# The second and fourth weight sums of a down product, on GpSimd instead of VectorE

### What is the reference?

```python
h2 = rmsnorm(x, pre_norm_mlp[l])
y = jnp.square(jax.nn.relu(h2 @ w_up[l])) @ w_down[l]
x = x + rmsnorm(y, post_norm_mlp[l])
```

### What does the change do?

`second` and `fourth`, the same subtractions of the same tiles, are taken out of VectorE's program and put into GpSimd's, with semaphores of their own. In each quarter GpSimd now makes both `second`, queues the two accumulating DMAs, and makes both `fourth`. `second` waits for `third` and the arrival of `d`; `fourth` waits for VectorE's `lo` of the `b` piece. The rounding by ScalarE and the second load of `d` wait for the new semaphores.

```diff
                     elif n in SUMMED:
-                        e.wait_ge(*to("sc", q, SUMMED[n], jj))
+                        e.wait_ge(*(to("sc", q, "s3", jj) if n == 4 else to("sp2" if n == 2 else "sp4", q, jj)))
...
-            def second(q, jj):
-
-                e.wait_ge(*arrived("d", jj, q))
-                e.wait_ge(*to("sc", q, "s3", jj))
-                e.tensor_tensor(slot("d", jj), slot("d", jj), slot("c", jj), ALU.subtract).then_inc(*up("sc", q, "s2", jj))
-
-            def fourth(q, jj):
-
-                e.wait_ge(*to("lo", piece(q, 1, jj)))
-                e.tensor_tensor(slot("b", jj), slot("b", jj), slot("d", jj), ALU.subtract).then_inc(*up("sc", q, "s4", jj))
-
...
                     if n in (0, 1):
                         third(q, n)
-                    if n in (2, 3):
-                        second(q, n - 2)
...
-                    if (q, n) == (0, 1):
-                        second(0, 1)
-                    if n in (2, 4):
-                        fourth(q, n // 2 - 1)
...
+            def second(q, jj):
+
+                e.wait_ge(*arrived("d", jj, q))
+                e.wait_ge(*to("sc", q, "s3", jj))
+                e.tensor_tensor(slot("d", jj), slot("d", jj), slot("c", jj), ALU.subtract).then_inc(*up("sp2", q, jj))
+
+            def fourth(q, jj):
+
+                e.wait_ge(*to("lo", piece(q, 1, jj)))
+                e.wait_ge(*to("sp2", q, jj))
+                e.tensor_tensor(slot("b", jj), slot("b", jj), slot("d", jj), ALU.subtract).then_inc(*up("sp4", q, jj))
+
             for q in range(4):
                 for jj in range(2):
-                    e.wait_ge(*to("sc", q, "s2", jj))
+                    second(q, jj)
+                for jj in range(2):
+                    e.wait_ge(*to("sp2", q, jj))
                     e.wait_ge(*to("lo", piece(q, 0, jj)))
                     e.dma_start(slot("a", jj), slot("d", jj), accum_op=ALU.add).then_inc(semaphore(f"sum_a{jj}"), 16)
+                for jj in range(2):
+                    fourth(q, jj)
...
-                    e.wait_ge(*to("sc", q, "s4", jj))
+                    e.wait_ge(*to("sp4", q, jj))
                     load_down("d", jj, q, 1)
```

### Where does the old version spend its time?

How to read it: one execution, slowest core, us unless ns; L and a number is a source line. 1 busy time by engine, 2 the same in 40 slices (tenths; PEclk the granted TensorE clock), 3 DMA queues, 4 the chain that set the end, 5 groups by cost and what they waited for, 6 DMA issues and landing times.

```text
span 928.3 us, 13427 instructions
## 1 busy us (share of the span) xinstructions
PE 919.0 (99%) x5050; PEld 750.9 (81%) x5050; DVE 657.3 (71%) x1163; ACT 483.0 (52%) x880; POOL 113.8 (12%) x122
## 2 busy tenths in 40 slices
PE   9999999999999999999999999999999999999997
PEld 8778777777898777777777889988888888888886
DVE  7668759888749787766564751879556857775787
ACT  6455346355555355644543324578646435634554
POOL 2003202431040001100000213000000000000015
PEclk9999999999999999999999999999999999999999
DMA  7322112112232411212212355433633453363245
GB/s 252 96 87 68 47 47 80 58 46 80 91 114 88 168 46 55 77 54 78 65 50 69 114 181 182 159 91 90 225 100 95 146 160 100 82 203 115 68 100 151
DMA packets 28048, 97.01 MB, mean 104 GB/s; under 512 B 3280, under 2 KB 4240, under 8 KB 27728
## 3 DMA queue, kind: packets, MB, share of 16 engines
q1 hardware_dynamic: 24864, 85.04, 28.2%
q0 software_dynamic: 2544, 6.62, 3.9%
q10 hardware_dynamic: 576, 4.49, 1.3%
HBM read 85.65 MB, written 4.19 MB: 97 GB/s over the span
## 4 chain that ended last, share of the span: by engine, by line
PE 85%; DVE 9%; ACT 3%; issue 2%; DVEq 0%; ACTq 0%
PE PB L446 13%; PE PB L448 12%; PE PB L447 12%; PE PB L1046 5%; PE PB L1047 5%; PE PB L1048 5%; PE PB L653 4%; PE PB L690 3%; PE PB L668 2%; DVE wl L1559 2%; PE PB L893 2%; PE PB L894 2%; PE PB L895 2%; PE PB L491 2%; PE PB L487 2%
## 5 line engine op out<-in xcount | busy, mean ns | idle before, releaser
L446 PE MATMUL PB<-hh,wh 128*128 128x512 f32 x576 | 234.9, 408 | 0.0
L448 PE MATMUL PB<-hh,wl 128*128 128x512 f32 x576 | 224.7, 390 | 0.0
L447 PE MATMUL PB<-hl,wh 128*128 128x512 f32 x576 | 224.5, 390 | 0.0
L1559 DVE TENSOR_TENSOR wl<-raw,wh 128x1024 fp32r<-128x1024 f32 (+2 forms) x114 | 143.1, 1255 | 70.4 <-ACT wh L1071 70.1
L1071 ACT ACTIVATE wh<-raw 128x1024 fp32r<-128x1024 f32 (+2 forms) x114 | 116.4, 1025 | 71.2 <-PE PB L491 14.0
L446 PEld LDWEIGHTS PB<-hh,wh 128*128 128x128 f32 x576 | 108.1, 188 | 28.1 <-issue 6.2
L448 PEld LDWEIGHTS PB<-hh,wl 128*128 128x128 f32 x576 | 108.1, 188 | 23.3
L447 PEld LDWEIGHTS PB<-hl,wh 128*128 128x128 f32 x576 | 108.3, 188 | 22.7 <-issue 1.9
L1238 ACT ACTIVATE S<-S,sm 128x256 f32<-128x256 f32 (+3 forms) x96 | 50.6, 529 | 105.0 <-DVE sm L1662 80.7
L1071 ACT ACTIVATE wh<-AR 128x1024 fp32r<-128x1024 f32 x56 | 59.0, 1057 | 53.0 <-PE PB L1048 51.0
L1559 DVE TENSOR_TENSOR wl<-AR,wh 128x1024 fp32r<-128x1024 f32 x56 | 68.0, 1221 | 17.6 <-ACT wh L1071 17.4
(11 more groups left out here) (400 smaller groups left out, 1825.6 us busy)
## 6 DMA issues: line engine op xcount, KB each, us to landing
AR<-in_dn SPq DMA_DIRECT2D x40, 512.0 KB, 4.4
raw<-in_upe SPq DMA_DIRECT2D x28, 512.0 KB, 3.5
raw<-in_w2g SPq DMA_DIRECT2D x16, 512.0 KB, 3.4
raw<-in_w1e SPq DMA_DIRECT2D x10, 512.0 KB, 3.4
raw<-in_w1q SPq DMA_DIRECT2D x8, 512.0 KB, 3.5
raw<-in_woab SPq DMA_DIRECT2D x8, 512.0 KB, 3.5
AR<-AR POOLq DMA_DIRECT2D x8, 512.0 KB, 4.5
raw<-in_w2e SPq DMA_DIRECT2D x5, 512.0 KB, 4.3
```

The source lines that it names most:

```text
L446: e.matmul(bank[:], a[:, col(k)], xa[:, k, :], start=k == 0, stop=False)
L447: e.matmul(bank[:], a[:, col(k)], xb[:, k, :], start=False, stop=False)
L448: i = e.matmul(bank[:], b[:, col(k)], xa[:, k, :], start=False, stop=k == 7)
L1559: e.tensor_tensor(wl[c % 3][:, 0:n], raw_of(c), wh[c % 3][:, 0:n].bitcast(F32), ALU.subtract).then_inc(*up("lo", c))
```

### What were the times without the change?

| | |
|---|---|
| median of 3 runs | 929.79 us (929.73 to 930.12) |
| span of the profiled execution (its own time is not recorded apart from the span) | 928.3 us |
| TensorE (PE) busy | 919.0 us, 99% |
| VectorE (DVE) busy | 657.3 us, 71% |
| ScalarE (ACT) busy | 483.0 us, 52% |
| GpSimd (POOL) busy | 113.8 us, 12% |
| the eight `second` (L2173) on VectorE, 128x1024 | 1218 ns each, 635.7 to 869.0 us |
| the eight `fourth` (L2178) on VectorE, 128x1024 | 1218 ns each, 644.7 to 895.8 us |
| the accumulating DMAs (L2410) | 862 ns of GpSimd each, 4.5 us to landing |
| chain that ended last | PE 85%, DVE 9%, ACT 3%, issue 2% |

### What was expected?

The prediction took TensorE to bound the feed-forward stage, so nearly nothing could be gained; one first-quarter stall, 0.4 us in the sum, gave 929.8 + 0.4 = 930.2 us, between 929.2 and 932.4.

### Faster or slower?

Run time went up by 0.56%.

The changed kernel takes 934.89 us (median of 4 runs, 934.55 to 935.48) against 929.76 us for the kernel before on the same chip: a ratio of 1.0056 (95% interval 1.0042 to 1.0070), 5.1 us slower. The profiled execution took 935.48 us, with a span of 934.2 us.

The account below looks back on a forecast made before the run.

Parts of the forecast that it names:

- the slack: First quarter: a piece is wanted two pieces later, so 2 x 2.72 - 1.06 - 1.22 = 3.2 us cover VectorE's delay.
- TensorE bounds the stage, so VectorE's saving is worth nothing: Feed-forward stage: TensorE is busy nearly throughout, with only 0.06 us of idle time to give back.
- A sum on GpSimd costs VectorE up to 2.2 us: Beside each moved 128x1024 subtraction: contention slows VectorE by up to 2.2 us, estimated for a sum twice as long.
- its 1.09 us: Beside a 128x512 GpSimd subtraction: VectorE's `lo` took 2.31 us against 1.22 alone, 1.09 us more.
- Ahead of 640 us the two `second` cost VectorE 2 x 2.2 - 1.2 = 3.2 us: First quarter, before 640 us: both moved `second` delay VectorE by 3.2 us, about equal to the slack there.
- The 0.06 us of idle time after 640: TensorE busy 29.94 of the 30 us after 640: only 0.06 us of idle time to give back.
- `second` starts earlier, so the accumulating DMA does not come later: Each quarter: GpSimd is free when `third` or `lo` ends, so neither accumulating DMA nor second load of `d` comes later.
- The stall is paid once: First quarter: TensorE stalls once for 0 to 1 us, counted as 0.4 us in the sum.
- Quarters two to four absorb the rest: Quarters two to four: VectorE has over a third of its time free, so the contention is absorbed.
- The strongest way to the slower side: First quarter: larger contention puts VectorE some 3 us beyond its slack, each later `lo` late too, about 933 us.

### Why was the prediction wrong?

The prediction was 930.2 us, at most 932.4, with one stall of up to 1 us in the first quarter; measured were 934.89 us. **The main cause:** in the first quarter VectorE waits twice for a whole GpSimd subtraction, 2.2 us each, ahead of the subtraction that makes the low half (`lo`) of the second down piece. That piece had 1.4 us of slack, so TensorE stood still for 3.0 us, and lost 1.3 us more behind it at half clock. With all four sums of the first quarter put back on VectorE, and twelve left on GpSimd, the kernel took 930.67 us, so they carry 4.2 us of the loss of 5.1. With only the two `second` of the first quarter on GpSimd it took 933.61 us against 929.70, so these two alone make 3.9 us.

**The step that failed** is the slack: 3.2 us were to cover VectorE's delay, and there were 1.4 us at the second down piece and none at the third. Point by point:

- *TensorE bounds the stage, so VectorE's saving is worth nothing:* right. With ten of the sixteen sums on GpSimd, those of the middle quarters and the `second` of the last, the time was 929.83 us, a ratio to the kernel before of 0.9998 (0.9989 to 1.0007).
- *A sum on GpSimd costs VectorE up to 2.2 us:* right in size, though it was taken for a slowing. It is a wait to the end: a VectorE step of 0.43 us that started 0.1 us after a GpSimd subtraction of 2.44 us took 2.62 us, while two additions with one operand in PSUM took their usual 1.28 us together beside another one. The row from which the prediction took its 1.09 us shows the same: GpSimd ended at 533.25 + 1.60 = 534.85 us, and `lo` 1.09 us after that, nearly its own time. The 1.09 us was thus about what was left of a GpSimd subtraction already under way, and that twice this figure met the 2.2 us was partly luck. The Trainium skill states in "SBUF — State Buffer", section "Who interferes with whom", that a VectorE instruction with two inputs in SBUF contends for an exclusive lock with a GpSimd instruction that reads SBUF, and that one with at most one SBUF input, outside the two-port performance modes, does not; the trace agrees, by the numbers just given.
- *Ahead of 640 us the two `second` cost VectorE 2 x 2.2 - 1.2 = 3.2 us:* not at the second down piece. The 1.2 us is the `second` that VectorE no longer makes, and it stood in VectorE's order behind the `lo` of that piece (635.72 against 634.59 us). Ahead of it nothing was saved, and the cost is 4.4 us. For the third piece the 3.2 us is right.
- *The slack is 3.2 us, two beats of 2.72 us less the split itself:* this failed, and it decides. The beat was read at 651 to 654 us, and the sum lets each split begin at once; around 635 us `lo` stands behind other work of a VectorE that is never idle. At the second piece `lo` had ended at 635.81 and TensorE wanted it at 637.22: 1.4 us. At the third piece TensorE waited for `lo` even in the kernel before, at 640.20 us. The 0.06 us of idle time after 640 that the prediction read as nothing to win is this very wait, a sign that there was no slack. Cost and slack make 4.4 - 1.4 = 3.0 us at the one piece and 3.2 - 0 at the other, not 0 to 1. In the profile of the kernel with only the two `second` moved, where the clock did not fall, 3.2 us were lost.
- *`second` starts earlier, so the accumulating DMA does not come later:* right for `second` (629.68 and 637.42 against 635.72 and 642.40 us), wrong for the first of the two DMAs, which GpSimd queues behind both `second`: 639.79 against 637.25 us, 0.74 us of which lay before the stage. No trace shows TensorE waiting for it.
- *The stall is paid once:* it was paid with interest. From 641 to 644 us the granted clock was 0.50 of full, 1.2 GHz in place of 2.4, with 7 matmuls in 3 us where the kernel before has 14 in the same window. No term of the sum had this. Of the 1.3 us lost there some 0.2 would have gone at the third piece in any case.
- *Quarters two to four absorb the rest:* right for the second and third, where TensorE was busy in 100.00 of 100 and 90.00 of 90 us. The last quarter lost 0.8 us to its two `fourth`; with these also put back the time went from 930.67 to 929.83 us.
- *The strongest way to the slower side was a larger loss of the same kind, at 933 us:* that is in the main what happened, and its size was short by the half clock and the last quarter.

That it is the place and not the number of the sums is shown most sharply by a run whose time was not foreseen either. With one of the sixteen, the later `second` of the first quarter, back on VectorE, the kernel took 936.47 us. The first stall shrank to 0.8 us, as 2.2 - 1.4 says, but GpSimd was now held up at its DMA and then made both `fourth` back to back, and a VectorE addition of 0.68 us waited for the pair, 5.45 us. With nothing but these two `fourth` on GpSimd the time was 933.36 us, with nothing but the earlier `second` 931.05. So the loss of such sums does not add up by count. In the trace of the run at 936.47 us TensorE falls behind by 1.0 us at the second and third pieces, by 2.8 at the pair, by 1.8 at half clock and by 0.8 in the last quarter, 6.4 of the 6.8 us that the run lost; 0.3 us more was there before the first of the sums.

What stays open is when the clock falls after a stall of this length. It fell in the profile of the changed kernel, and by the mean clocks in three of six executions of the kernel with only the two `fourth` moved (some 1.3 us each); it did not in the profile of the kernel with only the two `second` moved, after the same 2.85 us.

### What carries over to other kernels?

In this kernel work moved from VectorE to GpSimd did not give VectorE back its time where two-input SBUF instructions ran beside it: each sum freed 1.22 us and could hold VectorE for 2.2, and two in a row for 4.8. Before such a move, look in the timeline for the pieces that VectorE delivers last in its densest stretch, read the slack of each at its own place and not elsewhere, and count as saved only what stood ahead of it in the engine's order. A short idle time of the engine that bounds the stage, with a waiting instruction behind it, says that the slack there is nil. Let GpSimd work run where the slack is, and not in pairs.

### What did the runs show of the hardware?

- GpSimd's subtraction of 128x1024 float32 took 2.40 us undisturbed, twice VectorE's 1.22, and 3.32 us in the median for `fourth`, which often started beside a running `lo` and waited for it in its turn.
- A VectorE instruction that waits is not always let in between two GpSimd instructions: the addition beside the pair of `fourth` took 5.45 and 5.47 us, through both. In the changed kernel a `lo` did get in between the pair.
- The granted clock fell to half after stalls of TensorE of 2.85, 2.62 and 2.60 us in three traces and not after one of 2.85 us in a fourth; after a stall of 0.7 us it stayed full in both traces that have one.
